# Moving the splits of the first output panel's two weight pieces from ahead of the head planes to the attention's last units

## The diff under test

The two calls of `ahead` for the pieces of the first two output panels go from the place ahead of the loop over the 16 head planes into the callback `beside(u)`, which runs at the end of each round of the attention's loop: on ScalarE in rounds 13 and 15, on VectorE in rounds 14 and 16. The splits themselves, their sizes and their order stay.

```diff
 def act(act, idx, n, b):
         for t, o in enumerate((A + 2, B + 2, B, A + 2)):
             copied_kv(t, o)
-        for s_ in range(2):
-            ahead(hi, act, u, s_)
         for f in range(16):
...
         def beside(u):
...
+            if u in (13, 15):
+                ahead(hi, act, panel(b, 1, 0), (u - 13) // 2)
 def dve(dve, idx, n, b):
         assert st.n - at0 == Q_ROPED
-        for s_ in range(2):
-            ahead(rest, dve, panel(b, 1, 0), s_)
         for f in range(16):
...
         def beside(u):
...
+            if u in (14, 16):
+                ahead(rest, dve, panel(b, 1, 0), (u - 14) // 2)
             if u == 4:
```

## The program it belongs to

```python
def hybrid_mixer(h, ...):
    z = h @ w_in
    ...
    qa = rms_norm_2(c_q, mla_q_norm) @ mla_w_uq          # 6 heads of 64 + 32
    kva = rms_norm_2(c_kv, mla_kv_norm) @ mla_w_ukv
    y_a = block_attention(q_a, k_a, v_a, (MLA_NOPE + MLA_ROPE) ** -0.5)
    y_b = block_attention(q_b, k_b, v_b, GQA_DIM ** -0.5)  # 6 heads of 64
    ...
    y_c = u * mixed.reshape(B, S, W_C)
    y = jnp.concatenate([rms_norm_2(y_a, ...), rms_norm_2(y_b, ...), rms_norm_2(y_c, ...)], axis=-1)
    return y @ w_out
```

## Baseline

| | before |
|---|---|
| time, median of 3 runs | 3678.36 us (3675.21 to 3678.8) |
| the profiled execution: its time, its span | 3672.12 us, 3670.2 us |
| TensorE matmul busy | 3514.1 us, 96% |
| TensorE weight load busy | 2921.1 us, 80% |
| VectorE busy | 1978.2 us, 54% |
| ScalarE busy | 1473.4 us, 40% |
| splits on ScalarE, L217 | x563, mean 1059 ns |
| splits on VectorE, L221 | x563, mean 1225 ns |
| TensorE's turns of the head planes, L1774 | x128, in two stretches, from 2328.4 and up to 3054.8 us |

### Its profile

One profiled execution on the slowest core, in us unless ns is written; L12 is line 12 of the kernel. 1 busy time (PEld: TensorE's weight loads), 2 busy tenths in 40 slices (PEclk: granted clock), 3 DMA queues, 4 the chain that ended last, 5 costly groups with the idle time before them and its releaser, 6 DMA issues.

```text
span 3670.2 us, 54762 instructions
## 1 busy us (share of the span) xinstructions
PE 3514.1 (96%) x21540; PEld 2921.1 (80%) x21540; DVE 1978.2 (54%) x2724; ACT 1473.4 (40%) x2212; POOL 20.7 (1%) x38
## 2 busy tenths in 40 slices
PE   8999986799999999999999999999999999999998
PEld 7888765678887888897778888778888897788887
DVE  4442479854435443335754424755777357567753
ACT  3332432243323332335643324655544247454432
POOL 0000000000000000000000000000000000000000
PEclk9999996699999999999999999999999999999999
DMA  3223220022232223222022233112333330122232
GB/s 130 95 94 100 75 75 4 7 80 97 97 95 84 97 94 94 83 91 75 18 81 97 96 95 94 33 35 82 98 98 94 99 98 13 64 87 94 97 97 90
DMA packets 84098, 296.08 MB, mean 81 GB/s; under 512 B 9504, under 2 KB 9504, under 8 KB 83680
## 3 DMA queue, kind: packets, MB, share of 16 engines
q1 hardware_dynamic: 82512, 288.24, 24.5%
q0 software_dynamic: 1424, 5.51, 0.4%
HBM read 291.61 MB, written 2.10 MB: 80 GB/s over the span
## 4 chain that ended last, share of the span: by engine, by line
PE 87%; DVE 9%; ACT 2%; issue 1%; DMA 0%; DVEq 0%; SPq 0%; ACTq 0%
PE PS L254 23%; PE PS L245 22%; PE PS L246 22%; PE PS L351 2%; PE PS L354 2%; PE PS L352 2%; DVE WK L2573 2%; PE PS L1013 2%; PE PS L1024 1%; PE PS L1037 1%; PE PS L385 1%; DVE H_LO L478 1%; ACT WHI L217 1%; DVE WLO L221 1%; PE PS L392 1%
## 5 line engine op out<-in xcount | busy, mean ns | idle before, releaser
L245 PE MATMUL PS<-WK_R,WHI 128*128 128x512 f32 (+1 forms) x3712 | 1445.2, 390 | 17.9 <-DVE WLO L221 7.6
L246 PE MATMUL PS<-WK_R,WLO 128*128 128x512 f32 (+1 forms) x3712 | 1439.1, 388 | 0.0
L221 DVE TENSOR_TENSOR WLO<-RAW,WHI 128x1024 fp32r<-128x1024 f32 x563 | 689.2, 1225 | 1197.3 <-ACT WHI L217 1194.7
L217 ACT ACTIVATE WHI<-RAW 128x1024 fp32r<-128x1024 f32 x563 | 596.1, 1059 | 1008.2 <-PE PS L254 828.1
L245 PEld LDWEIGHTS PS<-WK_R,WHI 128*128 128x128 f32 x3712 | 699.5, 188 | 172.2 <-issue 26.5
L246 PEld LDWEIGHTS PS<-WK_R,WLO 128*128 128x128 f32 x3712 | 699.6, 188 | 142.4 <-issue 0.7
L254 PE MATMUL PS<-H_LO,WHI 128*128 128x512 f32 x2680 | 671.7, 391 | 3.9 <-DVE H_LO L478 3.9
L254 PEld LDWEIGHTS PS<-H_LO,WHI 128*128 128x128 f32 x2680 | 502.2, 188 | 116.1 <-DVE H_LO L478 13.1
L254 PE MATMUL PS<-HID_LO,WHI 128*128 128x512 f32 x1056 | 263.2, 389 | 0.0
L254 PEld LDWEIGHTS PS<-HID_LO,WHI 128*128 128x128 f32 x1056 | 197.9, 188 | 40.9
L1205 DVE SCALAR_TENSOR_TENSOR SC<-SC,VEC 128x511 f32<-128x511 f32 x176 | 132.2, 751 | 110.5 <-ACT SC L1172 98.6
(11 more groups left out here) (378 smaller groups left out, 3481.1 us busy)
## 6 DMA issues: line engine op xcount, KB each, us to landing
RAW<-in_ffn_gu SPq DMA_DIRECT2D x176, 512.0 KB, 3.4
RAW<-in_f_up SPq DMA_DIRECT2D x88, 512.0 KB, 3.6
RAW<-in_ffn_dn SPq DMA_DIRECT2D x64, 512.0 KB, 3.5
RAW<-in_c_in SPq DMA_DIRECT2D x32, 512.0 KB, 3.5
RAW<-in_f_dn SPq DMA_DIRECT2D x32, 512.0 KB, 3.5
RAW<-in_ffn_dn SPq DMA_DIRECT2D x32, 384.0 KB, 3.1
RAW<-in_a_in SPq DMA_DIRECT2D x22, 512.0 KB, 3.5
RAW<-in_b_out SPq DMA_DIRECT2D x16, 512.0 KB, 3.5
```

Of the source, the lines that this page charges most:

```text
L217: nc.scalar.activation(WHI[:, slot, :], RAW[:, slot, :], ACT.Copy).then_inc(S("w_hi"), 1)
L221: nc.vector.tensor_tensor(WLO[:, slot, :], RAW[:, slot, :], WHI[:, slot, :].bitcast(F32), ALU.subtract).then_inc(S("w_lo"), 1)
L245: pe.matmul(o, WHI[:, slot, w], hi(k), start=(first and b_ == 0), stop=False)
L246: pe.matmul(o, WLO[:, slot, w], hi(k), start=False, stop=False)
```

## Measured

About level: a run takes 0.16% less time than it did.

| | before | after |
|---|---|---|
| median of 20 runs | 3677.6 us (3672.08 to 3684.44) | 3671.54 us (3666.41 to 3677.1) |
| ratio after / before, 95% interval | | 0.9984 (0.9978 to 0.9990) |
| the profiled execution: its time, its span | 3672.12 us, 3670.2 us | 3672.91 us, 3671.0 us |

The medians are 6.06 us apart, 0.16%, and the interval puts the gain between 3.7 and 8.1 us. The two profiled executions do not show it in their spans: the one of before came to the first turned head plane at 2328.70 us, the one of after at 2334.07 us, 5.4 us later in code that the change does not touch. Single executions scatter by several us (the ranges above), so the traces are compared stretch by stretch, from one landmark to the next.

The account below looks back on a forecast made before the run. The prediction took VectorE to bound the head planes and TensorE the attention. 1.7 us a layer from the planes, nothing for the splits in the attention, gave 3678.4 - 3.4 = 3675.0 us, range 3670.5 to 3679.5 us.

Parts of the forecast that it names:

- stand 1.42 us for the first low part: Head planes: TensorE, done with the spatial product at 2332.51 us, stands 1.42 us until VectorE's first low part.
- the first low part at 2.8 us earlier: Head planes: without the splits ahead, the first low part could start near 2330.3 instead of 2333.10 us, about 2.8 us earlier.
- plane 4's at 1.7 us earlier: Head planes: plane 4 still waits for the spatial product; its low part falls near 2333.8 instead of 2335.49 us, 1.7 us earlier.
- carried 1.7 us through to the attention: Plane 4 to attention's start: VectorE nearly without a gap, so 1.7 us arrives, 3.4 us over the two layers.
- counted nothing for the splits in the attention: Attention: a split overruns its round by 0.1 to 0.2 us, rounds without one take that up; nothing counted.
- The way to slower that was named: Planes gain nothing, splits lengthen the attention's ring fully: 8.8 us, giving 3687.2 us; slower by over 0.2% had chance 0.03.
- VectorE sets the pace where the planes are made: Head planes: VectorE goes from the two splits straight into the four low parts and plane 4, while TensorE stands 1.42 us.
- The sum: Whole kernel: 3678.4 - 3.4 = 3675.0 us, 0.09% less, which counts as no change.
- The term for the head planes: Head planes, first turn to attention: 1.7 us gained a layer, 3.4 us over the two layers.

## Afterwards

### Why the prediction was right in its direction and short in its size

The main cause: the two splits stood ahead of the head planes on the chain by which a plane is turned by TensorE, rounded by ScalarE and given its low part by VectorE. Plane 4 needs the bank of the first plane, so TensorE, which has only the gMLP's spatial product to do meanwhile, stood for the first low part. Taking the splits out shortens the stretch from the first turned plane to the first attention score from 18.02 to 16.28 us in the first layer and from 19.57 to 17.93 us in the second. With the splits left in their old place but cut to 8 of 1024 columns, that stretch was 16.28 us as well and the whole kernel took 3672.13 us, against 3677.42 us for the kernel before in the same series; with the change it was 3671.54 against 3677.6 us. With each split done three times there, the stretch was 25.7 us and the kernel took 3688.95 us.

- The prediction had TensorE stand 1.42 us for the first low part and no longer. Right: with the change it goes from the spatial product to plane 4 without a wait.
- It had the first low part at 2.8 us earlier and plane 4's at 1.7 us earlier, held by the spatial product. Right: counted from the first turn, the first low part came 2.73 us earlier (4.40 to 1.67 us) and plane 4's 1.75 us (6.79 to 5.04 us). That is more than the 1.42 us of the stand, because in the kernel before plane 4's low part also stood behind the four before it on VectorE, up to 2335.58 us (2333.10 + 2.48).
- It carried 1.7 us through to the attention, 3.4 us in the two layers. Right: 1.74 us in the first layer. In the second it was 1.64 us, with a dip of the clock in both executions; up to the last row ahead of the dip it was 1.74 us there too (from the first turn to the eight turns behind the wait of 2.69 us, 11.46 before and 9.72 us after). Two kernels with the splits cut to 8 columns, one in the old place and one in the attention, had no dip there and took 16.30 and 16.29 us.
- It counted nothing for the splits in the attention. Right: with the change the attention took 85.73 and 85.52 us in the two layers, with the moved splits cut to 8 columns 85.73 and 85.51 us. ScalarE's wait for the transposes fell from 15.7 to 13.0 us in that stretch, VectorE's for the scores from 13.4 to 11.3 us. The way to slower that was named, the splits lengthening each round of the attention by their full time, 8.8 us in all, did not come about.
- It said that VectorE sets the pace where the planes are made. That is half of it. With VectorE's splits moved alone and ScalarE's left in the old place, TensorE still stood 0.59 us, VectorE waited 2.56 us for ScalarE's first rounding, and 0.82 of the 1.74 us was gained; the other 0.92 us needed ScalarE's 2.00 us out of the way too. The sum had taken both out, so it did not suffer.
- The sum was 3.4 us, and the medians are 6.06 us apart (3.7 to 8.1 us). The term for the head planes was not what fell short: the stretches of the traces bear 1.74 us a layer, 3.5 us in all. What is left over lies outside them. The two kernels with the splits cut to 8 columns gained 5.3 and 4.6 us by their medians, and their intervals (0.9976 to 0.9994, 0.9979 to 0.9997) hold 3.5 us. Between 0.2 and 4.6 us of the change's gain is not found in any stretch. Nothing shows it coming from the place of the splits or the later loads: the two kernels differ in just that, and by 0.7 us.

A part of the rest goes along with the clock. Each run is on record with its granted clock, a mean over its span: 0.9779 on average over 27 runs of the kernel before, 0.9786 over the 11 runs of either kernel with the splits cut to 8 columns, 0.9784 over the 20 runs with the change, which are of another series. Among runs of one kernel, 0.001 more clock went with some 1.9 us less time. That is an estimate, one slope fitted to these runs and the 11 with VectorE's splits moved alone, with clocks listed to 0.001. At the same clock the two cut kernels are then 3.7 and 3.4 us below the kernel before, which is what the stretches bear, and the change 4.3 us, each with a standard error of 0.6 to 0.7 us, so that little of its gain is left to explain.

Why the clock was higher on average stays open. The traces show places where it dips. The granted clock was 0.91 in the second layer's head planes before and 0.90 after, and each of those stretches was some 1.6 us longer than an undisturbed one. At the entry to the stage behind the first layer's output product the clock was 0.84 before and 1.00 after, and from that stage's first product (2448.56 and 2452.31 us) to the second layer's first turn the executions took 588.81 and 585.85 us; behind the second layer it was the other way round, 1.00 and 0.81. These are the windows, before and then after, the first layer's entry above the second's (window, its length, busy time and number of instructions of five engines, then the granted clock, the DMA share and GB/s):

```profile
2444.00:2455.00 11.00, 8.67 (x32) 6.70 (x31) 4.01 (x5) 4.27 (x6) 0.00 (x0) 0.84 0.29 97
3157.00:3166.00 9.00, 7.04 (x31) 5.86 (x32) 4.46 (x7) 4.99 (x8) 0.00 (x0) 1.00 0.39 117
```

```profile
2448.00:2459.00 11.00, 8.67 (x39) 6.88 (x38) 4.71 (x7) 5.16 (x7) 0.00 (x0) 1.00 0.32 97
3156.00:3165.00 9.00, 7.17 (x25) 5.83 (x26) 3.05 (x3) 3.64 (x6) 0.00 (x0) 0.81 0.40 117
```

It is not shown that TensorE's shorter stands made such dips rarer. In their profiled executions the two kernels with the splits cut to 8 columns had no dip at these four places (the head planes of either layer and the two entries), the one with VectorE's splits moved alone had all four, and the one with each split done three times, in which TensorE stands longest, had them behind its long stands and at neither entry. One profiled execution of each kernel cannot tell how often they come.

### What to carry to other kernels

Work for a later stage, put ahead of a short chain that goes round between three engines, can be paid for by the engine that waits at the end of the round, even when the other two are far from busy over the whole span. Here 2.00 us of ScalarE and 2.36 us of VectorE, partly side by side, cost 1.74 us a layer ahead of the head planes. The same work cost nothing that shows in the attention, where TensorE was busy for 82.90 of 85.73 us and the idle time before a step, 0.9 to 1.0 us a wait, is about as long as a piece of the work, 1.06 and 1.23 us. The bound on the gain was the next thing that held plane 4, the end of the spatial product. The Trainium skill's page "Perfetto Trace Analysis", section "Optimization Strategies", advises to optimize the engines that keep the matmul engine waiting on the critical path; this trace agrees, with a stand of 1.42 us removed and 1.74 us gained a layer. Move the work off both engines of such a chain: off VectorE alone it gave 0.82 of the 1.74 us. Check it stretch by stretch, because a gain of 0.1% lies within the scatter of single executions (3666.41 to 3677.1 us with the change).

### What was not expected of the hardware

The same TensorE work behind the same waits took a different time in the two layers of one execution, by the clock that was granted. In the profiled execution of the kernel before, TensorE's waits ahead of the sixteen small products that sum the gMLP's squares (L1727) were the same in both layers, 1.42 and then 2.69 us. In the first layer these products took 1.95 us, with a clock of 1.00 over the stretch of the head planes, in the second 2.99 us, with 0.91, and the eight turns ahead of them took 1.15 and 1.69 us. So behind the same short waits the clock dipped once and once not. This is TensorE's timeline in the two layers:

```profile
2340.16 1.15 PE L1774 MATMUL PS<-CON,HID 128*96 128x128 f32 x8 [2.69 <-DVE HID_LO L2073]
2341.14 1.95 PE L1727 MATMUL PS<-CON,WK 128*128 128x128 f32 x16
...
3042.60 3.54 PE L1774 MATMUL PS<-CON,HID 128*96 128x128 f32 x24 [1.42 <-DVE WK_R L2073]
3048.83 1.69 PE L1774 MATMUL PS<-CON,HID 128*96 128x128 f32 x8 [2.69 <-DVE HID_LO L2073]
3050.31 2.99 PE L1727 MATMUL PS<-CON,WK 128*128 128x128 f32 x16
```

Behind a long wait the dip was the same in both layers. With each split done three times ahead of the planes, the granted clock was 0.76 on average over the stretch that ends with a stand of 8.63 us, and then 0.51, the lower of the two levels (1.2 GHz), for the whole of the 24 turns that follow, which took 5.31 us instead of 3.54; in the second layer they took 5.33 us, with 0.51 as well. The first layer, with the granted clock behind the 0.00 (x0):

```profile
2333.10:2343.74 10.64, 2.01 (x34) 1.76 (x33) 8.01 (x8) 7.33 (x10) 0.00 (x0) 0.76 0.18 49
2343.74:2349.05 5.31, 5.30 (x24) 4.58 (x24) 5.03 (x9) 2.96 (x5) 0.00 (x0) 0.51 0.32 99
```

The Trainium skill's page "TensorE: Matmul & The Clock Gate", section "Part 1: The HAM clock gate", states that the array runs at 1.2 GHz when it has been idle. This run agrees, with the 0.51 granted behind 8.63 us of standing.
